# The second attention's steps taken in pairs on TensorE, with the band-masked maxima pieces between a pair's two sets of values

**Profile.** The page is one execution under the profiler, slowest core; times in us unless marked ns, Lnnn a source line. Parts: engine busy times, 40 slices in busy tenths (PEclk is TensorE's granted clock), DMA queues, the critical chain, the costliest instruction groups (busy, mean ns, idle before and its releaser), DMA issues.

```text
span 1502.7 us, 26249 instructions
## 1 busy us (share of the span) xinstructions
PE 1476.1 (98%) x10198; PEld 1268.9 (84%) x10198; DVE 989.5 (66%) x1500; ACT 706.6 (47%) x1229; POOL 667.3 (44%) x447
## 2 busy tenths in 40 slices
PE   6999999999999999999999999999999999999997
PEld 4888874578999989999899999865579998999997
DVE  5899877579778556476667655766634655456464
ACT  4645326762733424334243544355536454445365
POOL 0031026602656334353435433355645756556463
PEclk9999999999999999999999999999999999999999
DMA  9532110045224142244546211200012423224222
GB/s 374 215 129 99 44 43 1 2 174 184 93 90 149 64 138 93 64 163 150 186 139 216 94 59 57 74 26 1 1 57 99 126 71 127 85 84 142 93 91 84
DMA packets 51674, 157.04 MB, mean 105 GB/s; under 512 B 5568, under 2 KB 13120, under 8 KB 50016
## 3 DMA queue, kind: packets, MB, share of 16 engines
q1 hardware_dynamic: 51120, 155.17, 30.0%
q0 software_dynamic: 432, 0.20, 0.1%
HBM read 153.38 MB, written 2.10 MB: 103 GB/s over the span
## 4 chain that ended last, share of the span: by engine, by line
PE 73%; ACT 2%; issue 2%; DVE 1%; POOL 0%; DVEq 0%; ACTq 0%
PE psum L3449 31%; PE psum L3476 13%; PE psum L3482 7%; PE psum L2862 6%; PE psum L3408 4%; PE psum L3134 3%; PE psum L3421 2%; PE psum L2938 2%; PE psum L3102 1%; PE psum L3032 1%; DVE product L1924 1%; PE psum L3119 1%; PE psum L3104 1%; PE psum L3106 1%; PE psum L3108 1%
## 5 line engine op out<-in xcount | busy, mean ns | idle before, releaser
L1181 POOL TENSOR_TENSOR flow<-fraw,fhi 128x512 fp32r<-128x512 f32 x168 | 232.8, 1405 | 100.2 <-ACT fhi L1629 90.7
L1629 ACT ACTIVATE fhi<-fraw 128x512 fp32r<-128x512 f32 (+1 forms) x272 | 163.3, 614 | 164.6 <-DMA fraw<-weights_dram 103.1
L3476 PE MATMUL psum<-gated,fhi 128*128 128x512 f32 (+1 forms) x1032 | 217.7, 355 | 0.0
L2862 PE MATMUL psum<-act,whi 128*128 128x512 f32 (+1 forms) x1008 | 215.5, 332 | 0.1
L1187 POOL TENSOR_TENSOR flow<-fraw,fhi 128x512 fp32r<-128x512 f32 (+1 forms) x96 | 125.9, 1331 | 180.5 <-ACT fhi L1629 179.9
L3476 PEld LDWEIGHTS psum<-gated,fhi 128*128 128x128 f32 x1032 | 169.2, 188 | 28.8 <-issue 0.3
L3449 PE MATMUL psum<-tlo,fhi 128*128 128x384 f32 (+1 forms) x608 | 187.9, 309 | 0.0
L3449 PE MATMUL psum<-thi,fhi 128*128 128x384 f32 (+1 forms) x608 | 187.8, 309 | 0.0
L2862 PEld LDWEIGHTS psum<-act,whi 128*128 128x128 f32 x1008 | 154.0, 189 | 20.8 <-issue 2.3
L2565 DVE SCALAR_TENSOR_TENSOR xT<-psum,mod,xT 128x512 f32<-128x512 f32 (+1 forms) x141 | 87.5, 654 | 95.8 <-PE psum L3482 95.8
L3449 PE MATMUL psum<-bhi,fhi 128*128 128x384 f32 (+1 forms) x456 | 140.6, 308 | 0.1
(11 more groups left out here) (293 smaller groups left out, 3340.4 us busy)
## 6 DMA issues: line engine op xcount, KB each, us to landing
fraw<-weights_dram SPq DMA_DIRECT2D x88, 512.0 KB, 3.8
adr_late<-adat_dram SPq DMA_DIRECT2D x49, 512.0 KB, 3.6
raw<-weights_dram SPq DMA_DIRECT2D x44, 512.0 KB, 3.4
fraw<-weights_dram SPq DMA_DIRECT2D x64, 256.0 KB, 2.8
adr<-adat_dram SPq DMA_DIRECT2D x26, 512.0 KB, 4.6
ada_w<-ada_dram SPq DMA_DIRECT2D x8, 1024.0 KB, 13.9
fraw<-weights_dram SPq DMA_DIRECT2D x32, 192.0 KB, 2.5
xT<-x_in_dram SPq DMA_DIRECT2D x3, 1024.0 KB, 16.8
```

The costliest lines, as they stand in the source:

```text
L1181: nc.gpsimd.tensor_tensor(low_piece(L, j, x), weight_piece(L, j, x), high_piece(L, j, x).bitcast(F32), ALU.subtract).then_inc(sem("f_lo"), 1)
L1629: A(high_piece(L, j, x)[:, 0:cols], source, ACT.Copy).then_inc(sem("f_hi"), 1)
L2862: last = MM(out_[:, o:o + t1 - t0], w_, a_[:, t0:t1], start=k == order[0] and j == 0, stop=k == order[-1] and j == 2)
L3476: MM(ps, wh_, a_[:, t0:t1], start=k == 0 and i == 0, stop=False)
```

**Starting point.**

| what | before |
|---|---|
| time, median of three runs | 1504.52 us (1503.32 to 1504.98) |
| profiled execution, span | 1502.7 us |
| TensorE busy, whole span | 1476.1 us (98%) |
| VectorE, ScalarE, GpSimd busy, whole span | 989.5, 706.6, 667.3 us |
| granted TensorE clock | 9 tenths or more in all 40 slices |
| 975 to 1100 us (second attention): TensorE busy | 124.74 of 125.00 us, clock 1.00 |
| 975 to 1100 us: VectorE, ScalarE, GpSimd busy | 78.88, 66.56, 73.60 us |

**Reference program.**

```python
def window_sink_attention(q, k, v, kc, vc, sink):
    ...
    def one(args):
        n, qblk = args
        start = n * Q_BLOCK
        kb = lax.dynamic_slice_in_dim(kp, start, band, axis=1)
        vb = lax.dynamic_slice_in_dim(vp, start, band, axis=1)
        ...
        valid = (jnp.abs(qpos[:, None] - kpos[None, :]) <= WINDOW) & (kpos >= 0)[None] & (kpos < L)[None]
        s_loc = jnp.einsum("bqhgd,bkhd->bhgqk", qblk, kb).astype(jnp.float32) * scale
        s_loc = jnp.where(valid, s_loc, -jnp.inf)
        s_ctx = jnp.einsum("bqhgd,bkhd->bhgqk", qblk, kc).astype(jnp.float32) * scale
        s_sink = jnp.broadcast_to(sink_l[None, :, :, None, None], s_loc.shape[:-1] + (1,))
        p = jax.nn.softmax(jnp.concatenate([s_loc, s_ctx, s_sink], axis=-1), axis=-1).astype(v.dtype)
        return (jnp.einsum("bhgqk,bkhd->bqhgd", p[..., :band], vb)
                + jnp.einsum("bhgqk,bkhd->bqhgd", p[..., band:band + s_ctx_len], vc))
```

**Change tried.** In the second attention TensorE takes the steps in pairs: the scores of the next two steps, their masks, the values of the pair's first step, a maxima piece with its band mask, the values of the second. The five pieces of a unit are put in a new order (near, far, near, far, ends): the two far pieces stand ahead of a pair's scores, the three masked ones between the two sets of values. The probabilities get a fourth buffer. The row of maxima of all units but the first goes through bank 7 in place of bank 0, between the pair's scores and their masks, so the sums wait for ScalarE's copy of it. ScalarE's and VectorE's queues are ordered to match. The first attention keeps its order.

```diff
-NPT = 3
+NPT = (3, 4)
...
-            units.append(dict(j=j, q0=0, nq=NX, slots=3, pieces=[far[0], ends, near[0], near[1], far[1]],
+            units.append(dict(j=j, q0=0, nq=NX, slots=3, pieces=[near[0], far[0], near[1], far[1], ends],
...
+PIECES_AROUND = {0: ((), (0,)), 2: ((1,), (2,)), 4: ((3,), (4,))}
+
+
+def pieces_around(i, a):
+
+    ahead, behind = PIECES_AROUND[a]
+    return [[(i + 2, p) for p in ps if i + 2 < len(UNITS[1])] for ps in (ahead, behind)]
...
-            return bank((7, 6)[L] if i == 0 else 0)
+            return bank(7 if L == 1 and i > 0 or L == 0 and i == 0 else 6 if L == 1 else 0)
...
+                def steps_by_two(i):
+
+                    exponential(i, 0)
+                    exponential(i, 1)
+                    if queries_at(1, i) is not None:
+                        q_high(1, queries_at(1, i))
+                    if i + 1 < len(units):
+                        minus_top(1, i + 1)
+                    exponential(i, 2)
+                    exponential(i, 3)
+                    if i >= 1:
+                        inverse(i - 1)
+                    exponential(i, 4)
+                    exponential(i, 5)
+                    if i + 1 < len(units):
+                        sink_share(1, i + 1)
+                    if i >= 1:
+                        out_high(i - 1)
...
+                def steps_by_two(i):
+
+                    if i >= 1:
+                        evacuate(i - 1)
+                    taken(1, pieces_around(i, 0)[1])
+                    if queries_at(1, i) is not None:
+                        q_low(1, queries_at(1, i))
+                    if i >= 1:
+                        denominators(i - 1)
+                    taken(1, pieces_around(i, 2)[0])
+                    if i >= 1:
+                        outputs(i - 1)
+                    taken(1, pieces_around(i, 2)[1])
+                    taken(1, pieces_around(i, 4)[0])
+                    if i >= 1:
+                        out_low(i - 1)
+                    taken(1, pieces_around(i, 4)[1])
...
+                if L == 1 and i >= 3:
+                    pe.wait_ge(*na("mul", 1, i - 2))
...
+                    if L == 1 and i + 2 < len(units):
+                        pe.wait_ge(*na("neg", 1, i + 3))
...
-                order = steps_of(L)
-                scores(0, 0)
-                scores_masked(0, 0)
-                for t, (i, a) in enumerate(order):
-                    before, after = pieces_beside(L, i, a)
-                    for piece in before:
-                        maxima(L, *piece)
-                        maxima_masked(L, *piece)
-                    if t + 1 < len(order):
-                        scores(*order[t + 1])
-                    for piece in after:
-                        maxima(L, *piece)
-                    if t + 1 < len(order):
-                        scores_masked(*order[t + 1])
-                    for piece in after:
-                        maxima_masked(L, *piece)
-                    values(i, a)
-                    if a == 0 and i >= 1:
-                        sums(i - 1)
-                    if a == rows_at(L, i) and i + 1 < len(units):
-                        rows(L, i + 1)
...
+                def steps_by_two(order):
+
+                    scores(0, 0)
+                    scores(0, 1)
+                    for t in range(0, len(order), 2):
+                        i, a = order[t]
+                        following = order[t + 2:t + 4]
+                        ahead, behind = pieces_around(i, a)
+                        for piece in ahead:
+                            maxima(1, *piece)
+                        for step in following:
+                            scores(*step)
+                        if a == 0 and i + 1 < len(units):
+                            rows(1, i + 1)
+                        for step in following:
+                            scores_masked(*step)
+                        values(i, a)
+                        for piece in behind:
+                            maxima(1, *piece)
+                            maxima_masked(1, *piece)
+                        if a == 0 and i >= 1:
+                            sums(i - 1)
+                        values(i, a + 1)
```

More of the change, by code:

```diff
@@ L323, in pieces_under, with pieces_beside @@
     return early[2 * (m - 5):2 * (m - 5) + 2] if m >= 5 else []
[L326 to L331, removed]
-    if i % 2 == 0:
[L333 to L339, removed]
+def pieces_beside(i, a):
+    n = len(UNITS[0])
+    if i % 2 == 0:
+        return [(i + 2, 0)] if a == 1 and i + 2 < n else []
+    return [(i + 2, a)] if i + 2 < n else []
+PIECES_AROUND = {0: ((), (0,)), 2: ((1,), (2,)), 4: ((3,), (4,))}
+def pieces_around(i, a):
+    ahead, behind = PIECES_AROUND[a]
+    return [[(i + 2, p) for p in ps if i + 2 < len(UNITS[1])] for ps in (ahead, behind)]
 UNITS = [attention_units(0), attention_units(1)]
@@ L490, in build @@
         bigr = [at(f"bigr{L}", [P, 2 * KT, T], (G, H)[L], F32R) for L in range(2)]
-        probT = [at(f"probT{L}", [P, NPT, 2, NX], (H, E + 3 * TILE)[L]) for L in range(2)]
+        O_PROBT = [[H + 8 * NX * c for c in range(3)], [E + 3 * TILE + 8 * NX * c for c in range(3)] + [O_CON]]
+        probT = [[at(f"probT{L}{c}", [P, 2, NX], o) for c, o in enumerate(O_PROBT[L])] for L in range(2)]
         O_OSB = [H + 4 * TILE, E + 7 * TILE]
@@ L1143, in sums_of_probabilities @@
                             pool.wait_ge(*na("add", L, u["d0"] + a - 1))
-                        so_far = (probT[L][:, (t - 1) % NPT, :, :] if a == 1 else acc[L])[:, :, qa:qb]
-                        nc.gpsimd.tensor_tensor(acc[L][:, :, qa:qb], so_far, probT[L][:, t % NPT, :, qa:qb], ALU.add) \
+                        so_far = (probT[L][(t - 1) % NPT[L]] if a == 1 else acc[L])[:, :, qa:qb]
+                        nc.gpsimd.tensor_tensor(acc[L][:, :, qa:qb], so_far, probT[L][t % NPT[L]][:, :, qa:qb], ALU.add) \
                             .then_inc(sem("a_add"), 1)
@@ L1503, in exponential @@
                     act.wait_ge(*na("S", L, t + 1))
[L1504 to L1507, removed]
+                    if t >= NPT[L]:
+                        act.wait_ge(*na("pv", L, t - NPT[L] + 1))
+                        act.wait_ge(*na("add", L, adds_before(L, t - NPT[L])))
+                    if L == 1 and t == 3:
+                        act.wait_ge(*na("rope", 1, 9))
+                    A(probT[L][t % NPT[L]][:, :, qa:qb], scored[t % 2][:, :, qa:qb], ACT.Exp, scale=SCALE) \
                         .then_inc(sem("a_exp"), 1)
@@ L1537, in out_high, with steps_alone @@
                     A(mix_tile(L, u)[0], osb[L][:, i % 2, 0:u["nq"]], ACT.Copy).then_inc(sem("a_ohi"), 1)
-                for i, u in enumerate(units):
+                def steps_alone(i, u):
                     short = len(u["steps"]) < 4
@@ L1542, in attention @@
                         exponential(i, a)
-                        if L == 0 and not short and 2 <= a < 6:
+                        if not short and 2 <= a < 6:
                             given_by_heads(*divmod(i // 2, 2), *divmod(a - 2, 2))
-                        if a == rows_at(L, i) + 1 and i + 1 < len(units):
-                            minus_top(L, i + 1)
-                        if L == 0 and short and a == 1 and i >= 2:
+                        if a == 1 and i + 1 < len(units):
+                            minus_top(0, i + 1)
+                        if short and a == 1 and i >= 2:
                             out_high(i - 2)
[L1549 to L1552, removed]
                         if a == (1 if short else 2) and i >= 1:
                             inverse(i - 1)
-                        if L == 0 and a == 2 and i >= 2:
+                        if a == 2 and i >= 2:
                             out_high(i - 2)
-                        if a == 4 and i >= 1 and L == 1:
-                            out_high(i - 1)
+                def steps_by_two(i):
[15 more added lines that the diff above has]
+                        out_high(i - 1)
+                for i, u in enumerate(units):
+                    if L == 0:
+                        steps_alone(i, u)
+                    else:
+                        steps_by_two(i)
                 if L == 0:
@@ L2097, in top, with taken @@
                 ins.then_inc(sem("a_top"), 1)
-            def taken(L, pieces, beside=None):
+            def taken(L, pieces):
                 for i_, p in pieces:
                     maxima(L, i_, p)
-                    if p == len(U[L][i_]["pieces"]) - 1 and beside != (5, 1)[p == 0]:
+                    if p == len(U[L][i_]["pieces"]) - 1 and (L == 1 or i_ < 2):
                         top(L, i_)
@@ L2199, in attention @@
                             evacuate(i - 1)
-                        if L == 0 and short and a == 0 and i >= 2 or L == 0 and not short and a == 0 and i + 1 < len(units):
+                        if short and a == 0 and i >= 2 or not short and a == 0 and i + 1 < len(units):
```

(73 more changed lines are left out.)

**Estimate beforehand.** TensorE was taken as the second attention's bound. Six units losing 2.1 us, the last two giving back 2.4 and a start costing 0.5 came to about nothing: 1504.5 us, between 1499.8 and 1508.0.

**Outcome.** Run time stayed within half a per cent, up by 0.38%.

| what | before | after |
|---|---|---|
| time, median | 1504.18 us (4 runs) | 1510.09 us (4 runs, 1508.43 to 1510.76) |
| ratio to before | | 1.0038 (95% interval 1.0025 to 1.0052) |
| profiled execution, span | 1502.7 us | 1509.0 us |
| TensorE busy, 975 to 1110 us | 134.74 of 135 us | 126.61 of 135 us |
| first output product behind the attention | 1100.30 us | 1106.14 us |

The kernel became slower by 0.38%, 5.9 us between the medians, and in the two traces 5.84 us are there when the first output product starts.

What follows compares the result with a forecast made beforehand.

Steps and rivals of the forecast that it cites:

- The two last units: Units 6 and 7 of the second attention, without pieces: values stand back to back, sparing TensorE turns, 2.4 us gained in all.
- Six units with pieces: Units 0 to 5 of the second attention: two new waits outweigh the savings, 0.35 us lost each, 2.1 us together.
- 0.45 us of savings: Per unit with pieces: two waits that the maxima pieces have today and a spared TensorE turn at the row turn.
- two new waits on VectorE: In units 0 to 5, TensorE waits at the second far piece and at the row turn, about 0.4 us each.
- The start: Beginning of the second attention: it gets longer, costing some 0.5 us.
- The strongest way to slower: VectorE's chain of reduction, outputs, reduction and top falls behind 0.6 us more in six units: 1508 us; slower had chance 0.22.

**Why the prediction was wrong.**

The prediction was 1504.5 us, no change, between 1499.8 and 1508.0; the kernel took 1510.09 us, 0.38% more than before. (Each of the attention's eight units has six steps, which TensorE now takes two at a time.) The main cause is at the end of the second attention, and it was not in the sum: there TensorE stands for 3.19 us waiting for GpSimd, and then works at half clock.

- **The two last units, which have no maxima pieces (score products from which VectorE takes the row maxima of a later unit) to carry, would give back 2.4 us: this step failed.** It counted TensorE's turns alone and put the wait for GpSimd at nothing. The sum over the last unit's probabilities needs GpSimd's adds, and these start only when TensorE has summed the unit before, out of the same buffer. From there GpSimd took 8.0 us (1095.53 to 1103.49), and TensorE had work for 4.95 us (1095.40 to 1100.35). It stood for 3.19 us and then ran its sums for the most part at half clock, 2.60 us in place of 1.48. With TensorE itself summing the last unit's last four steps, the kernel took 1507.13 us, 3.0 us less, and its end was 2.77 us shorter although TensorE did 1.72 us more of sums. So that wait cost about 4.5 us: a forecast gain of 2.4 became a loss of 1.85. TensorE's own saving was about as forecast: without the 4.5 us these units would have gained 2.6. In the kernel before, GpSimd's adds of that unit ended (1098.74) just ahead of the sums that read them (1098.82), and TensorE had 7.94 us of work beside them: an engine with 0.08 us to spare was left out of the forecast. Of the 3 us of that work which are missing now, 1.80 are not TensorE getting faster: two score sets with their masks were put ahead of the sums that release the buffer.
- **Six units with pieces would each lose 0.35 us net: right.** The forecast took 0.45 us of savings, spared turns of TensorE from one kind of product to another and waits that fall away, from two new waits on VectorE of about 0.4 each, and the unit grew from 14.83 to 15.18 us. That both waits are what was lost was tried apart: with the second far piece (the one that waited for a maximum) put between two score sets the unit took 14.83 us, with the row turn (TensorE's turning of the maxima into a row) put behind the masks 14.84, with both, and the sums at the end moved too, 14.50. Hence pairing spares 0.33 us a unit (0.45 was the estimate) and its order of pieces and rows puts 0.69 on top.
- **The start would cost 0.5 us: mis-sized, it was some 1.6.** From the first score product to the first values of the second unit the attention took 4.37 us longer; 2.38 of that is work only moved ahead (two score sets, their masks and a row turn), and 0.35 is the first unit's own loss. Two causes are seen in the trace. TensorE stood 0.60 us ahead of the fourth step's scores, for ScalarE's second exponential: with two score buffers and no values in between there was nothing to fill it. And the low part of the next queries, a subtraction, took 2.26 us on VectorE beside GpSimd's adds, so that the maximum behind it came late. The second is borne out in part: with the row turn moved, the subtraction ran in 0.68 us and the first unit was 1.03 us shorter, of which 0.34 are the moved row turn's, as in the other units. The first was not tried alone, and some 0.3 us of the 1.6 stay without a cause.
- **The strongest way to slower was VectorE falling behind by another 0.6 us a unit (1508 us): it didn't happen.** The five periods from unit 1 on together took 75.91 us, 15.18 each.

The sum, in the prediction's own terms: units 2.1 us (2.1 forecast), start 1.6 (0.5), end 1.85 (-2.4): 5.6 of the 5.84 measured at the first output product; the other 0.24 came ahead of the attention and is no sign of the change. With the end and both waits of a unit taken away together, the kernel took 1502.36 us, 0.16% under the kernel before (ratio 0.9984, 0.9974 to 0.9993), and in its trace the attention is 1.24 us shorter than before; so pairing does help here, and what the timed change lost was in the order around it.

The Trainium skill bears on two of these. "TensorEngine Tiling (Array Packing)" of the Trainium skill, section Tiling Modes, says that "Changing tiling mode (not just tile) drains the TensorE"; the trace agrees in so far as a four-matmul maxima piece takes 0.43 us behind values, which have another mode, and 0.24 behind scores, which have its own. "SBUF — State Buffer" of the Trainium skill, section SBUF: two separate sides, says that a VectorE instruction with two SBUF inputs and a GpSimd instruction that reads SBUF share a pair of ports, which the one that starts first holds for its whole instruction, the other being blocked. The trace agrees: where an add had begun 0.12 us earlier, it took 1.83 us and the subtraction 2.26, ending 0.55 behind it; where the subtraction took 0.68, the add took 2.38. There the two start within 0.02 us of each other, too near to tell which was first.

**What to carry to other kernels.**

When a change speeds up the bound engine at the end of a stage, or moves its work ahead of the product that releases a helper, follow the slowest helper from its release to its last result: here 8.0 us of GpSimd adds behind a shared buffer, while TensorE had work for 5 in place of 7.9. Price a reordering not by the turns it spares alone but by the distance that it leaves between a bank's reader and its next writer; here one set of values (0.80 us) was too short for a maximum of 0.97 us, and one score set more was enough. When work moves from the tail of a stage into its head, compare whole stretches, or the shift (2.4 us here) reads as a loss at one end and a gain at the other.

**What the runs showed of the hardware.**

A wait of TensorE of 3.19 us was followed by a granted clock of 0.90 from 1103 to 1104 us, where its sums start, and of 0.50 from 1104 to 1106 us: the sums took 1.75 and 0.85 us where they took 1.05 and 0.43 at full clock. The stretch of 1106 to 1108 us, with the first output products, has 0.70, that of 1108 to 1110 us 1.00 again. The price of this wait on TensorE was therefore 1.1 us more than the wait, up to the first output product. "TensorE: Matmul & The Clock Gate" of the Trainium skill, section Part 1: The HAM clock gate, names 1.2 and 2.4 GHz as the two states, an idle engine falling to the lower; these rows, with 0.50 and 1.00, agree with it.
